# x in four loads with its norm ahead of the modulation, latent projection alternating with modulation weights, rotary key computed transposed

## The chip, the cores and the metric

The kernel runs as one program on the 8 cores of a Trainium2 chip (two dies, cores 0 to 3 and 4 to 7). Every core does the same instructions on its own 64 query tokens and reads the same weights from memory. The metric is device time in microseconds (us), of the slowest core. The engines of a core are PE (TensorE; PEld is its weight load), DVE (VectorE), ACT (ScalarE), POOL (GpSimd) and SP (SyncE, used here only to start transfers). Each has its own instruction stream, run in order; they are tied together by semaphores. Transfers started by SP, ACT and POOL go to queues of their own, which share the core's 16 DMA engines.

## The reference

One backbone layer on 512 latent tokens of width 2048 (batch 1) with 256 context tokens, in float32. What matters here is its beginning:

```python
mod = silu(c) @ w_ada + b_ada;  sh1, sc1, gt1, sh2, sc2, gt2 = split(mod, 6)   # modc likewise from c_ctx
h  = rms(x, g_pre_mix) * (1 + sc1) + sh1        # 512 latent tokens;  hc from ctx, with modc
qa, ka, va, cq, ckv, kpe, ga, gb = split_in(h @ w_in)                          # ka, va, ckv, kpe also of hc
kn, val = split(rms(ckv, mla_g_kv) @ w_kv_b);   kp = rope(kpe)                 # no rope for context keys
# A: neighbourhood attention (qa, ka, va)   B: latent attention (cq -> q, keys [kn, kp])
y = (sigmoid(ga) * (oa @ w_branch_a) + sigmoid(gb) * (ob @ w_branch_b)) @ w_out
x = x + gt1 * rms(y, g_post_mix);  h2 = rms(x, g_pre_ffn) * (1 + sc2) + sh2
x = x + gt2 * rms(peer(h2), g_post_ffn)          # 128 x 128 product-key choice, 128 expert rows of peer_u, peer_v per token
```

`rope` turns the pair (x1, x2) of the two 32-wide halves into (x1 cos - x2 sin, x1 sin + x2 cos).

## The kernel before, in words

**Layout.** Each core holds all 768 tokens transposed: `x_kv` has the 448 that its own neighbourhood attention needs (64 own, 128 band, 256 context), `x_rest` the other 320; both as 16 blocks `k` of 128 channels. fp32 matmuls stand in the trace as two records each.

**The weight ring.** All weights that PE multiplies by pass through a ring of three slots (`W_SLOTS`, up to 2 MB each) in the order of the list `UNITS`. SP (L230 to L234) starts the load of unit n as soon as unit n-3 is done (`unit_done`). The order before: 8 units `ada1` (2 MB each, the first modulation, sh1 and sc1), then four times (two `ada1`, one `ckv` of 0.5 MB), then the last four `ckv`, `kpe` (0.5 MB), 5 `ka` (1 MB), `qa` and `ka` in turn, `va` and `cq` in turn, and so on.

**The start.** SP loads `cvec`, x in two transfers (L226, L227), seven small constants, then the ring. ACT squares the 16 blocks of x (L296, L297) once all of x has landed, DVE adds them up (L493); PE sums over channels (L850, L851), behind its first four `ada1` units; ACT takes the root, DVE the reciprocal (L495) and scales the 16 blocks of x (L498, L499). PE multiplies `ada1` four units to a group (L813); each group gives the modulation of four blocks: ACT copies the rows (L306), PE transposes them (L823, `mod_columns`), DVE adds bias and gain (L507, L512), then DVE modulates the even blocks in place (L518) and ACT the odd ones (L311). A `ckv` unit (L842) multiplies two modulated blocks for all 768 tokens. `kpe` (L871) multiplies all tokens by the 64 columns of the rotary key, with tokens on the output's partitions, 6 chunks of 128; DVE applies the rotation (`rope`, L543 to L549), PE transposes the result (L903) and ACT copies it to `kpT`.

**The second modulation on DVE.** gt1, sh2 and sc2 need 48 MB of `w_ada`. They don't go through PE: POOL loads them in 48 steps of 1 MB (L258) into two buffers `a_raw`, and DVE multiplies each by one column of silu(c) and adds it to `acc` (L530, `ada2(u)`); a load waits until the step two before it has been added (`a_used`). POOL starts the first when `ada1` unit 15 is done (`ADA2_FROM`). DVE's stream has 16 of the steps (`ADA2_EARLY`) behind the last modulated block, then the reciprocal for the norm of `ckv` (L538), then the rotation, then the other 32.

**What hangs on it.** POOL's next instruction behind the 48 loads is the clearing of `qz` (L260), the zero-padded queries of the neighbourhood attention. ACT fills `qz` (L359) and only then copies the first half of the values out of PSUM (`v_copy(0)`, L348, L349); PE's fifth `va` unit (L926) writes that PSUM space and waits for the copy:

```python
for u in range(ADA2):                                  # POOL, L255 to L260
    if u >= A_SLOTS: pool.wait_ge(a_used, u - A_SLOTS + 1)
    pool.dma_start(M.a_raw[:, u % A_SLOTS, :], a["ada2"][u])...
pool.wait_ge(unit_done, done("kpe", 0))
pool.memset(M.qz[:, :, :, :], 0.0).then_inc(qz_zero, 1)
```

PE's order from there: `kpe`, `ka` 0 (L882), wait for the normed `ckv` (L323 on ACT), `ka` 1, transposes of `ckv`, `ka` 2 to 7 with four `qa` units (L800), four times `va` and `cq`, then the fifth `va`. After it come the rest of the values, the loads of bias and mask (L373, L374), both attentions, output projection, the query of the expert layer, and from about 860 us the expert rows.

## Time and profile before

| | us |
|---|---|
| median of 3 runs (their range) | 1281.17 (1280.33 to 1288.4) |
| span of the profiled execution, slowest core (core 5) | 1273.7 |
| spans of the eight cores | 1251.8 to 1273.7 |
| what the median has beyond that span | 7.5 |
| PE busy | 979.4 (77%) |
| DVE busy | 426.6 (33%) |
| ACT busy | 107.0 (8%) |
| POOL busy | 156.6 (12%) |
| bytes moved, mean rate | 376.13 MB, 295 GB/s |
| chain that ended last, by engine | DMA 60%, PE 26%, DVE 7% |

The span runs from the first to the last instruction of the profiled execution; no other time is given for that execution, so the runs' median is set beside it. PE is busy for most of the span, but the chain that ended last is mostly transfers: for the expert rows 25% of the span, for the loads of the second modulation 16%.

### The profile page before, as it was taken

Reading aid. Unit: us, or ns where it says so; the run is one execution under the profiler, and the core shown is the slowest. Engines: PE = TensorE matmul, PEld = TensorE weight load, DVE = VectorE, ACT = ScalarE, POOL = GpSimd, SP = SyncE. Lnnn points to the kernel's source line nnn. Section 1 sums busy time; section 2 is a strip of 40 time slices with the busy share of each in tenths; the row PEclk is TensorE's granted clock in tenths of the full one; section 3 lists DMA queues with packets and bytes.
Section 4 is the critical chain, followed back from the end, with each engine's and each line's share of the span. In section 5 each row is a group of like instructions: output and inputs, shape, how many; then the busy total and the mean of one; then the engine's idle time right before and its main releaser. Section 6 shows DMA issues by size and latency. Waiting matters only on the chain.

```text
span 1273.7 us, 9882 instructions; the slowest of 8 cores (1251.8 to 1273.7 us)
## 1 busy us (share of the span) xinstructions
PE 979.4 (77%) x4153; PEld 443.0 (35%) x4153; DVE 426.6 (33%) x708; ACT 107.0 (8%) x227; POOL 156.6 (12%) x191
## 2 busy tenths in 40 slices
PE   0569899899999099689989765766777777777774
PEld 0223337454433033235466222213333333333331
DVE  2370054543223311031312101365444343443333
ACT  1421001110000100122101002010000000000000
POOL 1000000100000000000000000005322322232310
PEclk9969999899999599889999997996998989998898
DMA  8998767789989767868666998888999999999996
GB/s 260 335 311 273 256 215 281 279 301 308 327 297 321 260 229 257 284 208 298 253 240 224 319 345 299 279 314 278 344 341 328 338 346 332 338 340 330 340 342 241
DMA packets 47261, 376.13 MB, mean 295 GB/s; under 512 B 5344, under 2 KB 10096, under 8 KB 12144
## 3 DMA queue, kind: packets, MB, share of 16 engines
q0 software_dynamic: 26528, 192.97, 44.1%
q1 hardware_dynamic: 20400, 181.63, 42.1%
q10 hardware_dynamic: 288, 0.88, 0.2%
q8 instruction: 33, 0.54, 0.2%
q14 instruction: 12, 0.10, 0.0%
HBM read 374.94 MB, written 0.52 MB: 295 GB/s over the span
## 4 chain that ended last, share of the span: by engine, by line
DMA 60%; PE 26%; DVE 7%; issue 2%; SPq 2%; ACT 1%; POOL 1%; ACTq 0%; POOLq 0%; DVEq 0%
DMA u<-peer_u,idx 25%; DMA a_raw<-ada 16%; PE ps L800 8%; DMA w<-ada 5%; DVE acc L530 4%; PE ps L926 4%; PE ps L842 4%; DMA w<-wo 3%; DMA v<-peer_v,idx 2%; DMA w<-wq 2%; PE ps L1047 2%; DMA mask<-mask 2%; DVE u L758 1%; DMA w<-ckv 1%; PE ps L1075 1%
## 5 line engine op out<-in xcount | busy, mean ns | idle before, releaser
L758 DVE SCALAR_TENSOR_TENSOR u<-u,ps 128x1024 f32<-128x1024 f32 x128 | 151.5, 1219 | 226.7 <-DMA u<-peer_u,idx 217.5
L1190 PE MATMUL ps<-h_hi,ident_r 128*128 128x512 f32 x256 | 124.7, 487 | 99.2 <-DVE u L758 95.8
L530 DVE SCALAR_TENSOR_TENSOR acc<-a_raw,c,acc 128x2048 f32<-128x2048 f32 x48 | 112.9, 2351 | 167.2 <-DMA a_raw<-ada 166.8
L1200 PE MATMUL ps<-v,wz 128*64 128x512 f32 x512 | 132.2, 638 | 6.9 <-DMA v<-peer_v,idx 6.8
L926 PE MATMUL ps<-w,x_kv 128*128 128x512 f32 x192 | 93.3, 623 | 32.3 <-ACT val_end L349 31.7
L1190 PEld LDWEIGHTS ps<-h_hi,ident_r 128*128 128x128 f32 x256 | 53.4, 208 | 182.6 <-DVE u L758 170.0
L1191 PE MATMUL ps<-h_lo,ident_r 128*128 128x512 f32 x256 | 112.6, 440 | 0.0
L882 PE MATMUL ps<-x_kv,w 128*128 128x448 f32 x256 | 100.2, 551 | 5.3 <-ACT ckv_tok L323 5.3
L270 POOL DMA_INDIRECT u<-peer_u,idx x64 | 60.0, 938 | 278.4 <-DVE idx L726 188.7
L813 PE MATMUL ps<-w,csilu 128*32 128x256 f32 x512 | 44.9, 514 | 55.8 <-DMA w<-ada 55.8
L800 PE MATMUL ps<-w,h_own 128*64 128x512 f32 (+1 forms) x384 | 85.0, 586 | 0.0
L270 POOL DMA_INDIRECT v<-peer_v,idx x64 | 60.0, 937 | 161.9 <-PE ps L1200 153.4
L258 POOL DMA_DIRECT2D a_raw<-ada x48 | 25.4, 529 | 406.5 <-DVE acc L530 266.0
L882 PEld LDWEIGHTS ps<-x_kv,w 128*128 128x128 f32 x256 | 49.1, 194 | 54.8 <-issue 54.0
L842 PE MATMUL ps<-w,x_kv 128*128 128x512 f32 (+1 forms) x128 | 61.9, 616 | 5.2 <-DMA w<-ckv 5.2
L926 PEld LDWEIGHTS ps<-w,x_kv 128*128 128x128 f32 x192 | 34.6, 193 | 78.0 <-issue 75.1
L1200 PEld LDWEIGHTS ps<-v,wz 128*64 128x64 f32 x512 | 34.7, 147 | 77.4 <-issue 77.4
L1191 PEld LDWEIGHTS ps<-h_lo,ident_r 128*128 128x128 f32 x256 | 55.0, 215 | 7.5
L842 PE MATMUL ps<-w,x_rest 128*128 128x512 f32 (+1 forms) x96 | 47.8, 618 | 0.0
L813 PEld LDWEIGHTS ps<-w,csilu 128*32 128x32 f32 x512 | 19.2, 139 | 79.7 <-issue 50.5
L800 PE MATMUL ps<-w,yT 128*64 128x512 f32 x128 | 32.6, 655 | 17.7 <-DMA w<-wo 17.7
L800 PEld LDWEIGHTS ps<-w,h_own 128*64 128x64 f32 x384 | 26.3, 138 | 50.4 <-issue 49.1
(244 smaller groups left out, 753.9 us busy)
## 6 DMA issues: line engine op xcount, KB each, us to landing
a_raw<-ada POOLq DMA_DIRECT2D x48, 1024.0 KB, 7.8
w<-ada SPq DMA_DIRECT2D x16, 2048.0 KB, 14.6
w<-gate SPq DMA_DIRECT2D x16, 2048.0 KB, 11.0
w<-wo SPq DMA_DIRECT2D x8, 2048.0 KB, 14.5
w<-wq SPq DMA_DIRECT2D x8, 2048.0 KB, 14.0
...
```

The costliest lines, as they stand in the source:

```text
L270: pool.indirect_dma_start(slots[t % len(slots)][:, :], None, a[src], bass.IndirectOffsetOnAxis(ap=M.idx[:, t:t + 1], axis=0)).then_inc(ld[ ...
L530: dve.scalar_tensor_tensor(M.acc[:, s, :], M.a_raw[:, u % A_SLOTS, :], M.c1[:, k:k + 1], M.acc[:, s, :], ALU.mult, ALU.add).then_inc(a_use ...
L758: dve.scalar_tensor_tensor(rows, rows, 1.0, psf[:, 512 * b:512 * b + 1024], ALU.mult, ALU.mult, accum_out=M.dots[:, t, j:j + 1]).then_inc( ...
L800: t = pe.matmul(ps[half(h), bank, 0:width], xT[:, k0 + k, :], w[:, k, h, :], start=first and k == 0, stop=last and k == n - 1)
L813: t = pe.matmul(ps[32 * q:32 * q + 32, 7, 0:256], M.csilu[:, 2 * k:2 * k + 32], w[:, kk, 256 * q:256 * q + 256], start=(k == 0), stop=(k = ...
L842: t = pe.matmul(ps[rows_of, c, :], x, w[:, i, :], start=(k == 0), stop=(k == KD - 1))
L882: t = pe.matmul(ps[:, K_BANKS[b % 2], 0:NKV], w[:, k, :], M.x_kv[:, k, :], start=(k == 0), stop=(k == KD - 1))
L926: pe.matmul(ps[:, 1 + c, :], M.x_kv[:, k, P * c:P * c + P], w[:, k - k0, :], start=(k == 0), stop=(k == KD - 1))
L1047: pe.matmul(out, M.q_abs[:, s, r, :], M.ckvT[:, r, t0:t1], start=(r == 0), stop=False)
L1190: pe.matmul(out, pick, M.h2_hi[:, j, :], start=True, stop=False)
L1191: last = pe.matmul(out, pick, M.h2_lo[:, j, :], start=False, stop=True)
L1200: last = pe.matmul(ps[half(h), j, :], M.wz[:, t, :], v_slot[t % V_SLOTS][:, at:at + 512], start=(t == 0), stop=(t == OWN - 1))
```

## The change

- **x in four loads.** x comes in four groups of four blocks, `x_kv` and `x_rest` of each, from two arrays that are contiguous per partition (runs of 7168 and 5120 bytes in place of 1792 and 1280). ACT squares each group as it lands. The seven constants, and the new tables `key_cos`, `key_sin` (0.23 MB each) and `swap`, are loaded from ACT's queue, ahead of ACT's first instruction.
- **Norm first.** PE sums the squares before its first `ada1` unit. DVE scales 12 blocks before the first group's modulation, and the last four behind it.
- **Order.** After the first four `ada1` units each group is: one `ada1`, one `ckv`, three `ada1`, one `ckv`, columns. Two `ckv` units and `kpe` are left at the end.
- **Second modulation.** POOL may start its loads when `ada1` unit 8 is done. DVE adds 2 steps ahead of the third group's modulation, 3 ahead of the fourth's, and 4 behind the last, 9 ahead of the reciprocal for `ckv`; 8 more between the copies of the rotary key and its rotation; then 31.
- **Rotary key.** `kpe` is computed with its 64 dimensions on the output's partitions: the 448 tokens of `x_kv` on partitions 0 to 63, the 320 of `x_rest` on 64 to 127. PE swaps the halves by one matmul with `swap`; DVE makes key * cos + swapped * sin. `kpT` then lies in two halves, and the scores and the queries' rotary part follow it (448 + 320 columns in place of 512 + 256). PE waits for `kpT` ahead of the first `va` unit, no longer ahead of the first `qa`.

The rest of the kernel is as before. The diff, cut:

```diff
-UNITS = [("ada1", i) for i in range(8)]
-for i in range(4):
-    UNITS += [("ada1", 8 + 2 * i), ("ada1", 9 + 2 * i), ("ckv", i)]
-UNITS += [("ckv", i) for i in range(4, 8)] + [("kpe", 0)]
+UNITS = [("ada1", i) for i in range(4)]
+for g in range(MOD_GROUPS - 1):
+    UNITS += [("ada1", 4 * g + 4), ("ckv", 2 * g), ("ada1", 4 * g + 5), ("ada1", 4 * g + 6), ("ada1", 4 * g + 7), ("ckv", 2 * g + 1)]
+UNITS += [("ckv", 6), ("ckv", 7), ("kpe", 0)]
...
-ADA2_EARLY = 16
-ADA2_FROM = 15
+ADA2_BY_GROUP = (0, 2, 3, 4)
+ADA2_EARLY = sum(ADA2_BY_GROUP)
+ADA2_KPE = 8
+ADA2_FROM = 8
...
-    kv_at = region(ckv_at, ("ckv_tok", [P, NCH, RANK], F32), ("ckvT", [P, NRC, TC], F32), ("kpT", [P, TC], F32))
+    kv_at = region(ckv_at, ("ckv_tok", [P, NCH, RANK], F32), ("ckvT", [P, NRC, TC], F32), ("kpT", [P, NKV], F32), ("kpT_end", [P, TC - NKV], F32))
...
-            sp.dma_start(M.x_kv[:, :, :], a["xT"][:, :, 0:NKV]).then_inc(x_ld, 16)
-            sp.dma_start(M.x_rest[:, :, :], a["xT"][:, :, NKV:TC]).then_inc(x_ld, 16)
-            for name in ("ident", "ones", "halves", "iota", "vecs", "own_rope", "key_rope"):
-                sp.dma_start(m[name][:], a[name]).then_inc(const_ld, 16)
+            for g in range(MOD_GROUPS):
+                ks = slice(4 * g, 4 * g + 4)
+                sp.dma_start(M.x_kv[:, ks, :], a["x_kvT"][:, ks, :]).then_inc(x_ld[g], 16)
+                sp.dma_start(M.x_rest[:, ks, :], a["x_restT"][:, ks, :]).then_inc(x_ld[g], 16)
...
+            pool.memset(M.kpe[:, :], 0.0).then_inc(kpe_zero, 1)
...
+            for name in ("ones", "ident", "vecs", "halves", "iota", "own_rope", "swap"):
+                act.dma_start(m[name][:], a[name]).then_inc(const_ld, 16)
+            for name in ("key_cos", "key_sin"):
+                act.dma_start(m[name][:, :], a[name]).then_inc(kt_ld, 16)
             act.wait_ge(c_ld, 16)
             act.activation(M.csig[:, :], M.cvec[:, :], ACT.Sigmoid).then_inc(csig_ok, 1)
 
-            act.wait_ge(x_ld, 32)
             for k in range(KD):
+                if k % 4 == 0:
+                    act.wait_ge(x_ld[k // 4], 32)
...
-            act.wait_ge(kp_t, 1)
-            act.activation(M.kpT[0:64, :], psf[0:64, 2560:2560 + TC], ACT.Copy).then_inc(kpT_ok, 1)
...
-            for k in range(KD):
-                dve.tensor_tensor(M.x_kv[:, k, :], M.x_kv[:, k, :], M.xrs[:, 0:NKV], ALU.mult)
-                dve.tensor_tensor(M.x_rest[:, k, :], M.x_rest[:, k, :], M.xrs[:, NKV:TC], ALU.mult).then_inc(xn_ok, 1)
+
+            def ada2(u):
+                k, s = u % KD, u // KD
+                dve.wait_ge(a_ld[u % A_SLOTS], 16 * (u // A_SLOTS + 1))
+                if u:
+                    dve.wait_ge(a_used, u)
+                dve.scalar_tensor_tensor(M.acc[:, s, :], M.a_raw[:, u % A_SLOTS, :], M.c1[:, k:k + 1], M.acc[:, s, :],
+                                         ALU.mult, ALU.add).then_inc(a_used, 1)
+
+            def x_normed(k0, k1):
+                for k in range(k0, k1):
+                    dve.tensor_tensor(M.x_kv[:, k, :], M.x_kv[:, k, :], M.xrs[:, 0:NKV], ALU.mult)
+                    dve.tensor_tensor(M.x_rest[:, k, :], M.x_rest[:, k, :], M.xrs[:, NKV:TC], ALU.mult).then_inc(xn_ok, 1)
+
             dve.wait_ge(const_ld, 16 * 7)
-            dve.wait_ge(xn_ok, KD)
+            dve.wait_ge(csilu_ok, 3)
+            dve.wait_ge(acc_ld, 16)
+            x_normed(0, 12)
+            taken = 0
             for g in range(MOD_GROUPS):
                 ks = slice(4 * g, 4 * g + 4)
+                if g == 1:
+                    x_normed(12, KD)
+                for u in range(taken, taken + ADA2_BY_GROUP[g - 1] if g else 0):
+                    ada2(u)
+                    taken += 1
+                dve.wait_ge(xn_ok, min(4 * g + 4, KD))
...
+            for u in range(taken, ADA2_EARLY):
                 ada2(u)
             dve.wait_ge(ckv_root_ok, 1)
...
             dve.wait_ge(unit_done, done("kpe", 0))
-            rope(M.kpe, ps[:, 6, 0:64 * NCH].rearrange("p (c n) -> p c n", n=64), [M.kpe_t[:, :, i, :] for i in range(2)],
-                 M.key_rope[:, 0], M.key_rope[:, 1], kpe_mul, 1, kpe_ok)
-            for u in range(ADA2_EARLY, ADA2):
+            dve.wait_ge(kpe_zero, 1)
+            dve.tensor_copy(M.kpe[half(0), :], ps[half(0), 6, 0:NKV])
+            dve.tensor_copy(M.kpe[half(1), 0:TC - NKV], ps[half(1), 6, 0:TC - NKV]).then_inc(kpe_ok, 1)
+            for u in range(ADA2_EARLY, ADA2_EARLY + ADA2_KPE):
+                ada2(u)
+            dve.wait_ge(kpe_ok, 1)
+            dve.wait_ge(kt_ld, 32)
+            dve.tensor_tensor(M.kpT[:, :], M.kpe[:, :], M.key_cos[:, :], ALU.mult)
+            dve.wait_ge(kp_t, 1)
+            dve.tensor_tensor(M.kpe_s[:, :], ps[:, 6, 0:NKV], M.key_sin[:, :], ALU.mult).then_inc(kp_mul, 1)
+            dve.wait_ge(kp_mul, 1)
+            dve.tensor_tensor(M.kpT[:, :], M.kpT[:, :], M.kpe_s[:, :], ALU.add).then_inc(kpT_ok, 1)
+            for u in range(ADA2_EARLY + ADA2_KPE, ADA2):
                 ada2(u)
...
+            def kpe_unit():
+
+                w = w_ready("kpe", 0).rearrange("p (k n) -> p k n", n=64)
+                for k in range(KD):
+                    pe.matmul(ps[half(0), 6, 0:NKV], w[:, k, :], M.x_kv[:, k, :], start=(k == 0), stop=(k == KD - 1))
+                    t = pe.matmul(ps[half(1), 6, 0:TC - NKV], w[:, k, :], M.x_rest[:, k, :], start=(k == 0), stop=(k == KD - 1))
+                t.then_inc(unit_done, 1)
+
             pe.wait_ge(sq_sum, KD + 1)
             pe.wait_ge(const_ld, 16 * 7)
             pe.matmul(ps[:, 2, :], M.ones[:, :], M.xsum[:, 0:512], start=True, stop=True)
             pe.matmul(ps[:, 3, 0:TC - 512], M.ones[:, :], M.xsum[:, 512:TC], start=True, stop=True).then_inc(ss_ok, 1)
+            pe.wait_ge(csilu_ok, 2)
+            for i in range(4):
+                ada1_unit(i)
             mod_columns(0)
-            for i in range(4, 8):
-                ada1_unit(i)
-            mod_columns(1)
             pe.wait_ge(xroot_ok, 1)
-            for i in range(4):
-                ada1_unit(8 + 2 * i)
-                ada1_unit(9 + 2 * i)
-                ckv_unit(i)
-                if i % 2:
-                    mod_columns(2 + i // 2)
-            for i in range(4, 8):
-                ckv_unit(i)
-
+            for g in range(MOD_GROUPS - 1):
+                ada1_unit(4 * g + 4)
+                ckv_unit(2 * g)
+                for i in range(5, 8):
+                    ada1_unit(4 * g + i)
+                ckv_unit(2 * g + 1)
+                mod_columns(g + 1)
+            ckv_unit(6)
+            ckv_unit(7)
             pe.wait_ge(mod1_ok, 2 * MOD_GROUPS)
-            w = w_ready("kpe", 0).rearrange("p (k n) -> p k n", n=64)
-            for c in range(NCH):
-                for k in range(KD):
-                    for rows_of, x in chunk(c, k):
-                        t = pe.matmul(ps[rows_of, 6, 64 * c:64 * c + 64], x, w[:, k, :], start=(k == 0), stop=(k == KD - 1))
-            t.then_inc(unit_done, 1)
+            kpe_unit()
...
-            for c in range(NCH):
-                t = pe.transpose(psf[0:64, 2560 + P * c:2560 + P * c + P], M.kpe[:, c, :], M.ident[:, :])
-            t.then_inc(kp_t, 1)
+            pe.matmul(ps[:, 6, 0:NKV], M.swap[:, :], M.kpe[:, :], start=True, stop=True).then_inc(kp_t, 1)
...
-            pe.wait_ge(kpT_ok, 1)
...
             pe.wait_ge(ckvT_ok, NRC)
+            pe.wait_ge(kpT_ok, 1)
...
-                t = pe.transpose(ps[0:64, 2, P * c:P * c + P], M.qpe[:, c, :], M.ident[:, :])
+                for h in range(2):
+                    t = pe.matmul(ps[half(h), 2, P * c:P * c + P], M.qpe[:, c, :], M.ident[:, :], start=True, stop=True)
...
-                    for t0, t1, b in ((0, 512, 0), (512, TC, 1)):
-                        out = ps[:, 2 * (s % 2) + b, 0:t1 - t0]
+                    for b, out, t0, t1 in ((0, ps[:, 2 * (s % 2), 64:512], 0, NKV), (1, ps[:, 2 * (s % 2) + 1, 0:TC - NKV], NKV, TC)):
                         for r in range(NRC):
                             pe.matmul(out, M.q_abs[:, s, r, :], M.ckvT[:, r, t0:t1], start=(r == 0), stop=False)
-                        t = pe.matmul(out, M.qpT[0:64, s, :], M.kpT[0:64, t0:t1], start=False, stop=True)
...
+        "swap": con(np.kron(np.eye(2), np.kron([[0, 1], [-1, 0]], np.eye(32)))).astype(np.float32),
...
+    xT = tokens.T.reshape(KD, P, TC).transpose(1, 0, 2)
+
+    def by_dim(table):
+
+        out = np.zeros((2, 2, 32, NKV), np.float32)
+        out[0], out[1, :, :, 0:TC - NKV] = table[0:NKV].T, table[NKV:TC].T
+        return out.reshape(P, NKV)
...
-        "xT": np.ascontiguousarray(tokens.T.reshape(KD, P, TC).transpose(1, 0, 2)),
+        "x_kvT": np.ascontiguousarray(xT[:, :, 0:NKV]), "x_restT": np.ascontiguousarray(xT[:, :, NKV:TC]),
...
-        "key_rope": np.ascontiguousarray(key_rope.reshape(2, NCH, P, 32).transpose(2, 0, 1, 3)),
+        "key_cos": by_dim(key_rope[0]), "key_sin": by_dim(key_rope[1]),
```

## Rows read from the trace of the kernel before

**Rows 1.** Chain of work that ended last, 425 to 446 us: start, us, what.

```profile
427.48 2.36 DVE acc L530
430.13 5.50 DMA a_raw<-ada
435.66 2.36 DVE acc L530
438.83 0.97 POOL qz L260
441.10 1.45 ACT val L348
442.97 3.75 PE ps L926 x4
```

**Rows 2.** Waits, 0 to 445 us: waiter, releaser: us in total, times, longest.

```profile
POOL a_raw L258 <- DVE acc L530: 266.0, 46, 18.7
DVE acc L530 <- DMA a_raw<-ada: 166.8, 44, 14.9
ACT qz L359 <- POOL qz L260: 92.4, 1, 92.4
PE ps L926 <- ACT val_end L349: 31.7, 1, 31.7
PE ps L882 <- ACT ckv_tok L323: 5.3, 1, 5.3
```

**Rows 3.** Line L530 by stretch: length, busy (count), clock, DMA share, GB/s.

```profile
160.00:224.20 64.20, 30.56 (x13) 1.00 0.72 253
224.20:411.30 187.10, 69.22 (x30) 0.98 0.89 305
411.30:438.80 27.50, 8.38 (x4) 0.55 0.84 287
```

**Rows 4.** DVE in order of time: start, us, instruction, [idle before, releaser].

```profile
225.46 2.35 DVE L530 SCALAR_TENSOR_TENSOR acc<-a_raw,c,acc 128x2048 f32<-128x2048 f32 x1 [1.54 <-DMA a_raw<-ada]
...
237.84 0.18 DVE L538 RECIPROCAL ckv_rs<-ckv_root 128x6 f32<-128x6 f32 x1
...
444.23 2.35 DVE L530 SCALAR_TENSOR_TENSOR acc<-a_raw,c,acc 128x2048 f32<-128x2048 f32 x1 [1.69 <-DMA a_raw<-ada]
```

**Rows 5.** DMA issues, 0 to 100 us: KB each, us to landing.

```profile
x_rest<-xT SPq DMA_DIRECT2D x1, 2560.0 KB, 25.3
```

**Rows 6.** Stretches: length, busy (count) of five engines, clock, DMA share, GB/s.

```profile
4.00:27.00 23.00, 0.00 (x0) 0.00 (x0) 1.99 (x2) 0.00 (x0) 2.64 (x2) 1.00 0.98 290
...
60.00:90.00 30.00, 17.28 (x156) 7.32 (x156) 23.97 (x49) 5.59 (x12) 0.00 (x0) 0.71 0.99 341
90.00:140.00 50.00, 45.04 (x257) 17.72 (x250) 3.37 (x12) 5.41 (x11) 0.00 (x0) 0.90 0.84 274
```

**Rows 7.** Chain that ended last, 20 to 165 us: first `ada1`, a whole `ckv` unit, odd blocks.

```profile
37.18 3.67 PE ps L813 x32
...
112.09 11.28 PE ps L842 x28
...
160.92 1.04 ACT x_kv L311 x2
```

**Rows 8.** PE in order of time; L842 is a `ckv` unit, L800 a `qa` unit.

```profile
130.63 5.08 PE L842 MATMUL ps<-w,x_kv 128*128 128x512 f32 x7 [2.72 <-DMA w<-ckv]
...
137.90 3.31 PE L842 MATMUL ps<-w,x_kv 128*128 128x512 f32 x7
...
311.56 3.65 PE L800 MATMUL ps<-w,h_own 128*64 128x512 f32 x16
```

**Rows 9.** The `kpe` unit, line L871: count: ns min/median/max, first and last start.

```profile
L871 PE MATMUL ps<-w,x_kv x128: 219/275/275, 204.2 to 216.8; 128*128 128x64 f32 x96, 128*64 128x64 f32 x32
...
L871 PE MATMUL ps<-w,x_rest x96: 222/275/323, 215.0 to 224.1; 128*128 128x64 f32 x64, 128*64 128x64 f32 x32
```

**Rows 10.** Core 1: line L530 by a stretch, and the clearing of `qz`.

```profile
218.40:403.50 185.10, 76.82 (x33) 0.83 0.87 304
...
L260 POOL MEMSET qz<- x1: 970/970/970, 403.5 to 403.5; 128x1024 f32 x1
```

More of the change, by code:

```diff
@@ L109, in build @@
                    ("nmax", [P, 16], F32), ("nraw", [P, 4], F32), ("rsum", [P, 16], F32), ("rinv", [P, 16], F32),
[L110 removed]
+                   ("own_rope", [P, 2, 32], F32), ("swap", [P, P], F32),
                    ("h_own", [P, KD, OWN], F32))
@@ L119, in build @@
     region(rest_at, ("x_rest", [P, KD, TC - NKV], F32))
-    region(kv_at, ("sq", [P, 2, TC], F32), ("xsum", [P, TC], F32), ("xroot", [P, TC], F32), ("xrs", [P, TC], F32),
+    assert kv_at + 16384 >= region(kv_at, ("sq", [P, 2, TC], F32), ("xsum", [P, TC], F32), ("xroot", [P, TC], F32), ("xrs", [P, TC], F32),
            ("mrow", [P, 256], F32))
-    region(kv_at + 4 * PAIRS * NKV, ("kpe", [P, NCH, 64], F32), ("kpe_t", [P, NCH, 2, 32], F32))
+    assert kv_at + 4 * PAIRS * NKV + 14336 >= region(
+        kv_at + 16384, ("kpe", [P, NKV], F32), ("kpe_s", [P, NKV], F32), ("key_cos", [P, NKV], F32), ("key_sin", [P, NKV], F32))
     region(rest_at, ("qz", [P, PAIRS, 2, OWN], F32), ("qa_sb", [P, 512], F32), ("cqn", [P, 384], F32), ("cqT", [P, 6, OWN], F32),
@@ L178, in build @@
     v_ld = [sem(f"v_rows_loaded{i}") for i in range(V_SLOTS)]
-    (c_ld, const_ld, x_ld, acc_zero, acc_ld, a_used, g2_ld, g2_used, na_ld, c_stage_ld, subk_ld, out_st) = (sem(n) for n in (
-        "c_loaded", "consts_loaded", "x_loaded", "sums_cleared", "sums_seeded", "ada2_added", "gate2_loaded", "gate2_added",
+    x_ld = [sem(f"x_loaded{g}") for g in range(MOD_GROUPS)]
+    (c_ld, const_ld, kt_ld, acc_zero, acc_ld, a_used, g2_ld, g2_used, na_ld, c_stage_ld, subk_ld, out_st) = (sem(n) for n in (
+        "c_loaded", "consts_loaded", "key_tables_loaded", "sums_cleared", "sums_seeded", "ada2_added", "gate2_loaded", "gate2_added",
         "na_inputs_loaded", "late_inputs_loaded", "subkeys_loaded", "out_stored"))
@@ L382, in _ @@
             act.wait_ge(qp_t, 1)
-            act.activation(M.qpT[0:64, :, :], ps[0:64, 2, :].rearrange("p (c n) -> p c n", n=P), ACT.Copy).then_inc(qpT_ok, 1)
+            act.activation(M.qpT[:, :, :], ps[:, 2, :].rearrange("p (c n) -> p c n", n=P), ACT.Copy).then_inc(qpT_ok, 1)
             gate_copy(0)
@@ L425, in _ @@
                         act.wait_ge(ml_t, s - 1)
-                    act.activation(M.ml_p[:, s % 2, :], psf[:, 1024 * (s % 2):1024 * (s % 2) + TC], ACT.Exp,
+                    act.activation(M.ml_p[:, s % 2, :], psf[:, 1024 * (s % 2) + 64:1024 * (s % 2) + 64 + TC], ACT.Exp,
                                    bias=M.nmax[:, 8 + s:9 + s], scale=MLA_SCALE, accum_out=M.rsum[:, 8 + s:9 + s]).then_inc(ml_exp, 1)
@@ L523, in _ @@
             dve.tensor_copy(M.h_own[:, :, :], M.x_kv[:, :, 0:OWN]).then_inc(h_own_ok, 1)
-            def ada2(u):
-                k, s = u % KD, u // KD
-                dve.wait_ge(a_ld[u % A_SLOTS], 16 * (u // A_SLOTS + 1))
-                if u:
-                    dve.wait_ge(a_used, u)
-                dve.scalar_tensor_tensor(M.acc[:, s, :], M.a_raw[:, u % A_SLOTS, :], M.c1[:, k:k + 1], M.acc[:, s, :],
-                                         ALU.mult, ALU.add).then_inc(a_used, 1)
-            dve.wait_ge(csilu_ok, 3)
-            dve.wait_ge(acc_ld, 16)
-            for u in range(ADA2_EARLY):
+            for u in range(taken, ADA2_EARLY):
                 ada2(u)
@@ L1043, in _ @@
                         pe.wait_ge(ml_exp, s - 1)
-                    for t0, t1, b in ((0, 512, 0), (512, TC, 1)):
-                        out = ps[:, 2 * (s % 2) + b, 0:t1 - t0]
+                    for b, out, t0, t1 in ((0, ps[:, 2 * (s % 2), 64:512], 0, NKV), (1, ps[:, 2 * (s % 2) + 1, 0:TC - NKV], NKV, TC)):
                         for r in range(NRC):
                             pe.matmul(out, M.q_abs[:, s, r, :], M.ckvT[:, r, t0:t1], start=(r == 0), stop=False)
-                        t = pe.matmul(out, M.qpT[0:64, s, :], M.kpT[0:64, t0:t1], start=False, stop=True)
+                        t = pe.matmul(out, M.qpT[half(b), s, :], M.kpT[half(b), 0:t1 - t0], start=False, stop=True)
                     t.then_inc(ml_s, 1)
```

12 lines of the change are left out of this document (4 added, 8 removed).

## The prediction

> **What bounds the kernel now.** I read four views, in this order. The chain of work that ended last, around 440 us, shows which wait ends last in the stage that is changed: a load into `a_raw`, its addition on DVE, the next load, again and again, then POOL's clearing of `qz` at 438.8, ACT's copy of the values, and at 443.0 PE's fifth `va` unit [rows 1]. The table of waits shows the price: PE stood idle 31.7 us there, all behind `qz`; ACT had waited 92.4 us for it; POOL's loads waited 266.0 us for DVE to free a buffer, and DVE 166.8 us for loads [rows 2]. The table of line L530 by stretches counts steps of the second modulation: 13 were begun by 224.2 us, where `kpe` ends, 30 more by 411.3, where PE has finished everything ahead of the fifth `va`, and three more by 438.0 (the last stretch's 4 counts one already running) [rows 1, 3]. So the time at which the stage ends is that of the 46th step, and PE's own path has 31.7 us of slack. The last view, other cores: on core 1 `qz` is cleared at 403.5 [rows 10], so the stream's pace differs between cores; the slowest core is the one timed.
>
> Behind 443 us the chain (rest of the values, bias and mask, attentions, expert rows) keeps its order, and every load of it starts on something that PE or DVE has done. I therefore let the end move with `qz`, 1 us for 1 us. The sum is made against the profiled span, 1273.7; the median of the runs, 1281.2, lies 7.5 above it, and I add that to every case.
>
> **The change part by part.**
>
> *x and constants.* x is 6.3 MB. From 4 to 27 us the engines were 98% busy but moved 290 GB/s; from 60 to 90 us 341 at 99% [rows 6]. With long runs at 341 those 23 us become 19.6. The tables add 0.33 MB, 1 us. Between 0 and 5 us are gained on x's landing at 27.2 (issued at 1.9, landed 25.3 us later [rows 5]); I take 3. ACT's nine issues ahead of its sigmoid delay silu(c) by some microseconds; the first `ada1` lands about 30 us later, which hides it.
>
> *Norm first.* DVE scales x some 30 us sooner, hidden behind `ada1` loads: the engines are 99% busy to 90 us [rows 6], so this gives earlier work to PE, not earlier weights. The first `ada1` unit starts near 34 in place of 37.2 [rows 7]; at 2.1 MB and 341 GB/s (6.2 us) a unit, `ada1` 0 to 4 and `ckv` 0 have landed at 60.
>
> *Alternation.* What must still land before `ada1` 15 can run: 11 `ada1` (23.1 MB), five `ckv` (2.6 MB), and, new, the `a_raw` loads that DVE's order allows by then: 2 added ahead of the third group, 3 ahead of the fourth, 2 in the buffers, 7 steps or 7.3 MB. Together 33.0 MB: 97 us at 341 GB/s, 120 us at the 274 of 90 to 140 us, where PE alternated as it now will [rows 6]. So `ada1` 15 lands between 157 and 180. I take 169, the middle: the three-slot ring again leaves gaps while PE is in a `ckv` unit, but the `a_raw` loads fill part of them. From there only PE counts: `ada1` 3.7, `ckv` 5 11.3 [rows 7] and 1.8 more for its slow start (below), columns and first modulated block about 2 (the odd block's three pieces start at 160.9, 0.7 after the columns [rows 7]), `ckv` 6 and 7 22.6: 210.4. That is 6 us behind the 204.2 at which `ckv` ends before [rows 9].
>
> *Rotary key.* `kpe` took from 204.2 to 224.2: 224 records of 64 columns [rows 9]. Now it is 16 pairs of 448 and 320 columns on the two halves of the output. A `qa` unit, likewise two halves of the output at a time, does four pairs of 512 columns (16 records) in 3.65 us, 0.91 us a pair [rows 8]. Scaled to 448 columns 0.80, times 16: 12.8 us, 7.2 saved. `kpe` ends at 223.2 (bounds 211 to 234, from the two rates). Swap, copies, rotation, the queries' rotary part and the 448/320 split of the scores are each within 1 us of what they replace, and lie beside PE's `ka` units or before a wait that is longer.
>
> *The wait for the normed `ckv`.* DVE did 16 steps ahead of the reciprocal, which ran at 237.8, and PE waited 5.3 us [rows 2, 4]; with 9 steps it runs at once. These 5.3 us, the 7.2 of `kpe` and 2 of a cold restart make PE arrive at the fifth `va` near 402 in place of 411. All of it is hidden: PE then waits longer for `qz`. If that cover were gone, they would count in full.
>
> *The second modulation.* Its first loads start some 50 us earlier, but DVE takes them in fixed places. Ahead of the end of `kpe` it adds only 9 and finds 2 more in the buffers: 11 landed. Before, at the same point, 13 were added, the next lands 1.3 us later [rows 3, 4] and another is under way: 14.2 in all. The change is 3.2 steps behind at the same point of PE's work (2.8 to 4.0). From there weights and steps are the same, and before it took 213.8 us for 33 steps, 6.5 each. An extra step costs at least its bytes, 1.05 MB at 341 GB/s, 3.1 us; at most that mean 6.5. It is appended at the end, where PE stands still, and there five steps start between 427.48 and 444.23 [rows 1, 4]: 4.2 us each, which I take. 3.2 x 4.2 = 13.4.
>
> Sum: `kpe` ends 1.0 earlier (223.2 against 224.2), DVE's two copies ahead of the next step 1.0, missing steps 13.4: `qz` 13.4 us later, at 452. Profiled span 1287.1, time 1294.6, forecast **1294**. Its own range, from the two ends of `kpe`: 1282 to 1306.
>
> **A rule against the change.** The `ckv` unit that had waited 2.7 us for its weights took 5.08 us for its first seven records and 3.31 for the same seven of its second block [rows 8]; from 60 to 90 us, where every `ada1` waits, the granted clock is 0.71, so part of the stretch at 1.2 GHz and part at 2.4 [rows 6]. A wait thus costs a `ckv` unit 1.8 us, as charged above. The Trainium skill (TensorE: Matmul & The Clock Gate, Loop structure matters more than you think) holds against loops in which each matmul waits for a transfer that their matmuls run cold. By the row the time is 1294; by that rule, held over whole `ckv` units, it is that of rival 4.
>
> **The rivals.**
>
> 1. *The stream runs faster on the slowest core (faster).* Core 1 did 32 steps in the 185.1 us to its `qz` at 403.5 (the 33 count one already running), 5.8 us each, beside the same weights [rows 10]; core 5 needed 6.5. At 5.8, 33 steps give back 23 us; with `kpe` ending 5 us sooner as well, `qz` moves by 13.4 - 23 - 5 = -15 us: 1266. At an unmoved `kpe` it decides from 5.7 us a step on. For it: cores differ that much already. Against: the change takes no bytes out of the stretch behind `kpe`, and has to fit 3 more steps in.
> 2. *The engines saturate (no change).* Everything lands at 341 GB/s to `ada1` 15, `kpe` ends at 211, and the 13 us gained there pay for the steps: +1.2, 1282. For: the engines did saturate from 60 to 90. Against: 274 as soon as `ckv` units came in between [rows 6].
> 3. *Loads collide (slower).* The `a_raw` loads from `ada1` 8 on take their share of the engines just when PE waits for `ada1` 9 to 15, and the ring's gaps stay: `kpe` ends at 234, +24.2, 1305.
> 4. *PE stays at the low clock in `ckv` units that follow a wait (slower).* Each of three would take 11.3 us more, 33.9, of which 1.8 is counted: 1326. The second half of the unit at 130.6 speaks against it [rows 8].
>
> That the order doesn't come out as written is no rival here: every place is a fixed wait.
>
> **How the numbers follow.** No change is within 1%, 12.8 us either way. Chances: forecast 0.54 (its range straddles +12.8: 0.29 slower, 0.25 same), rival 1 0.13, rival 2 0.15, rival 3 0.13, rival 4 0.05. Faster 0.13, same 0.40, slower 0.47. The range 1270 to 1308 leaves out most of rival 1, rival 4 and the far end of the unknown step price (4.0 steps at 6.5 us would give 1307 by itself).
>
> **What will show it.** Steps: squares begin near 10 us; first `ckv` near 62; `ckv` ends near 210 and `kpe` 13 us later; no wait for the normed `ckv`; 9 steps added by then; PE at the fifth `va` near 402, waiting some 50 us for `qz` at 452; the same distance from there to the end. I am wrong if `qz` is cleared before 438, or if PE doesn't wait for it, or if the stretch behind 443 grows or shrinks by itself.

## The result, and the profile after

The changed kernel takes 1302.12 us (median of 20 runs, 1293.68 to 1361.19), against 1285.05 for the kernel before (20 runs, the three of the table above among them): a ratio of 1.0127, 95% interval 1.0108 to 1.0146. It is slower, inside the predicted range and on the predicted side. Ratios here compare undisturbed runs only (in some runs one die's cores are granted a lower clock), so a ratio can differ from that of two medians. The profiled execution took 1302.42 us; its slowest core is now core 2, with a span of 1300.6 against 1273.7 on core 5. Lines have moved: L511 is the step of the second modulation (L530 before), L952 the `va` unit (L926), L870 the `ckv` unit, L877 and L878 the key's unit, L263 and L265 POOL's loads and its clearing of `qz`.

The page of the changed kernel: shares of the chain that ended last by engine, and the group of the `va` unit (busy, mean ns of one, idle before it, releaser).

```profile
DMA 56%; PE 35%; DVE 6%; issue 1%; ACT 1%; POOL 1%; SPq 0%; ACTq 0%; DVEq 0%
...
L952 PE MATMUL ps<-w,x_kv 128*128 128x512 f32 x192 | 92.4, 618 | 53.6 <-ACT val_end L357 53.2
```

Its waits from 0 to 480 us (waiter, releaser: us in total, times, longest), to be laid beside [rows 2]:

```profile
POOL a_raw L263 <- DVE acc L511: 330.0, 46, 26.9
DVE acc L511 <- DMA a_raw<-ada: 182.9, 39, 15.0
ACT qz L367 <- POOL qz L265: 113.9, 1, 113.9
...
PE ps L952 <- ACT val_end L357: 53.2, 1, 53.2
```

PE's one large wait in this stage has grown from 31.7 to 53.2 us, behind the same chain. POOL waits 64 us more for VectorE to free a buffer (its loads also start some 44 us sooner); its longest single wait rose from 18.7 to 26.9 us. The wait for the normed `ckv` (5.3 us before) is gone.

The chain that ended last, 446 to 465 us (start, us, what); the kernel before has the same links in [rows 1]:

```profile
456.22 2.36 DVE acc L511
458.86 0.53 POOL a_raw L263
459.39 0.97 POOL qz L265
...
460.45 0.59 ACT qz L367
...
461.67 1.45 ACT val L356
463.12 0.28 ACT val_end L357
...
463.54 2.05 PE ps L952 x2
```

PE reached the fifth `va` at 463.54 - 53.20 = 410.3 us and stood until 463.5. `qz` is cleared at 459.4, before at 438.8: 20.6 us later. From PE's restart to the end it is 1300.6 - 463.5 = 837.1 us, before 1273.7 - 443.0 = 830.7. So 20.6 of the 26.9 us between the two spans have been lost when PE restarts, and 6 come behind it.

Where the steps stayed, in VectorE's order of time (start, us, instruction, [idle before, releaser]):

```profile
211.74 2.35 DVE L511 SCALAR_TENSOR_TENSOR acc<-a_raw,c,acc 128x2048 f32<-128x2048 f32 x1 [1.44 <-DMA a_raw<-ada]
222.04 0.19 DVE L556 RECIPROCAL ckv_rs<-ckv_root 128x6 f32<-128x6 f32 x1 [7.96 <-ACT ckv_root L329]
230.28 0.62 DVE L571 COPY kpe<-ps 64x448 f32<-64x448 f32 x1 [8.05 <-PE ps L878]
230.91 0.49 DVE L572 COPY kpe<-ps 64x320 f32<-64x320 f32 x1
231.44 4.81 DVE L511 SCALAR_TENSOR_TENSOR acc<-a_raw,c,acc 128x2048 f32<-128x2048 f32 x2
```

The ninth step ends at 214.1. Then VectorE is idle for 8 us until ScalarE has the root, and 8 more until the key's unit is done, with two landed loads in the buffers that nobody adds: the two steps at 231.44 follow without a gap. POOL has no free buffer: behind the load that it issues at 214.4 us the next comes at 234.1. The weight ring has no free slot either, and from 222.3 to 230.2 us the DMA engines move 11 GB/s:

```profile
222.30:230.20 7.90, 7.90 (x42) 3.17 (x39) 0.00 (x0) 3.55 (x6) 0.00 (x0) 1.00 0.03 11
```

(Columns as in [rows 6].) The kernel before did 16 steps ahead of the same reciprocal, at 237.8 [rows 4].

### The profile page after: what moved, and what is told of

Read it like the earlier page. It is cut to its first block, busy times and chain, and to the rows that moved or that the text cites. A ratio compares the mean times of both kernels' runs of the same rounds, so it can differ in the third digit from the quotient of the medians.

```text
span 1300.6 us, 9594 instructions; the slowest of 8 cores (1276.2 to 1300.6 us)
## 1 busy us (share of the span) xinstructions
PE 984.1 (76%) x4001; PEld 430.3 (33%) x4001; DVE 425.6 (33%) x707; ACT 106.5 (8%) x226; POOL 157.5 (12%) x192
## 4 chain that ended last, share of the span: by engine, by line
DMA 56%; PE 35%; DVE 6%; issue 1%; ACT 1%; POOL 1%; SPq 0%; ACTq 0%; DVEq 0%
DMA u<-peer_u,idx 25%; DMA a_raw<-ada 11%; PE ps L828 8%; PE ps L870 7%; PE ps L952 4%; DMA w<-wo 3%; DMA w<-ada 3%; DMA v<-peer_v,idx 3%; PE ps L910 3%; DVE acc L511 3%; DMA w<-wq 2%; PE ps L841 2%; DMA x_rest<-x_restT 2%; PE ps L1073 2%; DMA mask<-mask 2%; DVE u L786 1%
## 5 line engine op out<-in xcount | busy, mean ns | idle before, releaser
L511 DVE SCALAR_TENSOR_TENSOR acc<-a_raw,c,acc 128x2048 f32<-128x2048 f32 x48 | 112.9, 2351 | 183.5 <-DMA a_raw<-ada 182.9
L952 PE MATMUL ps<-w,x_kv 128*128 128x512 f32 x192 | 92.4, 618 | 53.6 <-ACT val_end L357 53.2
L263 POOL DMA_DIRECT2D a_raw<-ada x48 | 25.5, 531 | 426.8 <-DVE acc L511 330.0
L952 PEld LDWEIGHTS ps<-w,x_kv 128*128 128x128 f32 x192 | 34.5, 193 | 99.1 <-issue 97.4
L870 PE MATMUL ps<-w,x_kv 128*128 128x512 f32 (+1 forms) x128 | 63.2, 626 | 1.9 <-DVE x_rest L546 1.8
L828 PE MATMUL ps<-w,yT 128*64 128x512 f32 x128 | 38.1, 750 | 13.0 <-DMA w<-wo 13.0
L870 PE MATMUL ps<-w,x_rest 128*128 128x512 f32 (+1 forms) x96 | 47.8, 618 | 0.0
L828 PE MATMUL ps<-w,h2T 128*64 128x512 f32 x128 | 37.0, 741 | 5.1 <-DMA w<-wq 5.1
## 6 DMA issues: line engine op xcount, KB each, us to landing
w<-qa SPq DMA_DIRECT2D x4, 2048.0 KB, 12.8
```

The costliest lines, as they stand in the source:

```text
L511: dve.scalar_tensor_tensor(M.acc[:, s, :], M.a_raw[:, u % A_SLOTS, :], M.c1[:, k:k + 1], M.acc[:, s, :], ALU.mult, ALU.add).then_inc(a_use ...
L828: t = pe.matmul(ps[half(h), bank, 0:width], xT[:, k0 + k, :], w[:, k, h, :], start=first and k == 0, stop=last and k == n - 1)
L870: t = pe.matmul(ps[rows_of, c, :], x, w[:, i, :], start=(k == 0), stop=(k == KD - 1))
L952: pe.matmul(ps[:, 1 + c, :], M.x_kv[:, k, P * c:P * c + P], w[:, k - k0, :], start=(k == 0), stop=(k == KD - 1))
```

## The experiments

Twelve kernels, each timed against the kernel before on the same chip; that kernel ran in 1271 to 1273 us there, while the changed kernel was timed beside a median of 1285. The changed kernel was not run again on those chips, and the kernel before was not profiled there: its row below is from the first chip, and each row is one execution. So the ratio of one of its variants may differ from 1.0127 by about a per cent without any cause in the kernel, and between such variants I go by traces first.

This table has, for runs with the old clearing of `qz`, what the traces show over all eight cores: the mean number of steps begun by 224 and by 275 us, the mean time at which ScalarE starts to fill `qz`, and PE's wait for it.

| kernel | steps by 224 us | by 275 us | `qz` filled, us | PE's wait, us | ratio |
|---|---|---|---|---|---|
| before | 14.0 | 23.8 | 424.9 | none on four cores, 26 to 35 on four | 1 |
| key_eight | 14.1 | 24.4 | 429.6 | 19 to 30 | 0.9962 |
| after_steps | 11.8 | 21.1 | 441.4 | 33 to 44 | 1.0016 |
| before_fewer | 10.4 | 20.1 | 446.9 | 40 to 54 | 1.0114 |
| after_late | 9.4 | 18.8 | 448.2 | 55 to 65 | 1.0087 |
| changed kernel | 9.1 | 18.9 | 456.8 | 50 to 59 | 1.0127 |
| key_alone | 13.9 | 17.8 | 457.6 | 47 to 56 | 1.021 |
| after_const | 9.2 | 17.8 | 457.6 | 43 to 55 | 1.0247 |
| order_alone | 9.0 | 17.9 | 458.9 | 47 to 57 | 1.0291 |

Fewer steps by 275 us, later `qz`, with small exceptions among neighbours, whatever took the steps away. Between the ends of the table, (458.9 - 424.9) / (23.8 - 17.9) = 5.8 us a step. On the two profiled cores the count by 275 us is 23 before and 19 after (length, busy (count), clock, DMA share, GB/s):

```profile
0.00:275.00 275.00, 54.08 (x23) 0.94 0.82 277
0.00:275.00 275.00, 43.40 (x19) 0.90 0.79 261
```

**Take the link away: after_qz, before_qz.** `qz` is cleared among the loads (ahead of row block 12, and of 17 in the kernel before), not behind all 48.

```diff
             for u in range(ADA2):
+                if u == 12:
+                    pool.wait_ge(unit_done, done("kpe", 0))
+                    pool.memset(M.qz[:, :, :, :], 0.0).then_inc(qz_zero, 1)
                 if u >= A_SLOTS:
                     pool.wait_ge(a_used, u - A_SLOTS + 1)
                 pool.dma_start(M.a_raw[:, u % A_SLOTS, :], a["ada2"][u]).then_inc(a_ld[u % A_SLOTS], 16)
-            pool.wait_ge(unit_done, done("kpe", 0))
-            pool.memset(M.qz[:, :, :, :], 0.0).then_inc(qz_zero, 1)
```

> The changed kernel with POOL's clearing of qz moved from behind the 48 loads of the second modulation to ahead of the 13th, right behind kpe. Theory (the end of the stage is set by the 46th step through qz): PE's fifth va starts when PE arrives, near 410, and no longer waits 53 us; the next wait is then the queries' norm on DVE, which stands behind all 48 steps and two more in DVE's order (near 480 us): some 18 us less than the changed kernel, about 1284. Rival (the late kpe sets the end, the 46th step only coincides): no change, 1302.

> The kernel before with the same move, ahead of the 18th load. Theory: PE's 31.7 us wait goes, the next wait is again the queries' norm on DVE behind the stream, near 465 in place of 480: 10 to 16 us less, about 1270. Rival (the stream does not set the end before the change): no change, 1283.

Measured: after_qz 1.0061 (0.9997 to 1.0124), before_qz 0.9928 (0.9876 to 0.9980). PE's waits in after_qz:

```profile
PE ps L1001 <- ACT cqn L376: 40.2, 1, 40.2
PE ps L1038 <- DVE na_p L617: 13.0, 1, 13.0
```

and in before_qz:

```profile
PE ps L975 <- ACT cqn L368: 27.1, 1, 27.1
```

The wait for `val_end` is gone on every core; another took its place, for the queries' norm, of 35.6 to 45.6 us by core in after_qz and 11.4 to 29.8 in before_qz. That norm stands on VectorE behind the same 48 steps. `qz` was the first link that the late steps pull on, not the only one. The gain was overrated for after_qz (1.0061 is some 8 us below the changed kernel's 1.0127, where 18 were expected, and its interval nearly reaches 1.0127) and a little for before_qz (9 us, where 10 to 16 were expected).

**Give the steps back: after_steps.** Four more steps ahead of the reciprocal.

```diff
-ADA2_BY_GROUP = (0, 2, 3, 4)
+ADA2_BY_GROUP = (0, 2, 3, 8)
```

> The changed kernel with 13 in place of 9 steps added ahead of the end of kpe (8 in place of 4 behind the last modulated block). Theory (missing steps are what the change costs): 3 to 4 steps more by the end of kpe, at 4.2 us each, 10 to 16 us less than the changed kernel, about 1288; kpe itself ends where it did, near 230. Rival (the late end of kpe alone costs it): no change, 1302.

Measured: 1.0016 (0.9937 to 1.0095). `qz` comes 15.4 us sooner on the mean than in the changed kernel, and PE's wait on the slowest core is now

```profile
PE ps L952 <- ACT val_end L357: 42.6, 1, 42.6
```

This is what the theory of the missing steps gives, with the new order untouched. The interval is wide, though, and PE still waits on all eight cores.

**Take the loads out of the `ckv` units' way: after_late.** The loads start behind the last `ada1` unit; all nine early steps come behind the last group.

```diff
-ADA2_BY_GROUP = (0, 2, 3, 4)
+ADA2_BY_GROUP = (0, 0, 0, 9)
...
-ADA2_FROM = 8
+ADA2_FROM = 15
```

> The changed kernel with the loads of the second modulation started behind ada1 15 as before, and all 9 early steps behind the last modulated block. Theory of colliding loads (the early a_raw loads hold up ada1 9 to 15): kpe ends 8 to 15 us sooner, near 218, 9 steps are added by about then, and the time falls by some 8 us, to 1294. Rival (the gaps of the three-slot ring alone make kpe late): kpe still ends near 230 and the time stays at 1302 or above.

Measured: 1.0087 (1.0031 to 1.0143). PE's wait on the slowest core:

```profile
PE ps L952 <- ACT val_end L357: 64.9, 1, 64.9
```

The key's unit there (count: ns min/median/max, first and last start):

```profile
L877 PE MATMUL ps<-x_kv,w x32: 539/539/590, 203.8 to 215.5; 128*64 128x448 f32 x32
```

and in the changed kernel:

```profile
L877 PE MATMUL ps<-x_kv,w x32: 539/539/590, 218.0 to 229.7; 128*64 128x448 f32 x32
```

Without the early loads the key's unit starts 14 us sooner on these two cores (15 on the mean of eight); its copies come 6 us sooner on the mean of eight (221.6 against 227.6), where VectorE's ninth step holds them back. So the early loads do slow the stretch that they were put beside, as rival 3 has it: from 60 to 220 us PE waits 21.6 us for `ada1` weights in after_late and 30.0 in the changed kernel, and 1.8 for modulated blocks in both; where the rest of the 14 us goes was not separated. What PE gains is again spent waiting: up to 65 us. That the time is below the changed kernel's is not shown: the ratios lie 0.4% apart, on two chips.

**The same loss in the kernel before: before_fewer.**

```diff
-ADA2_EARLY = 16
+ADA2_EARLY = 12
...
-            pool.wait_ge(unit_done, done("ada1", ADA2_FROM))
+            pool.wait_ge(unit_done, done("ckv", 4))
```

> The kernel before, untouched but for its second modulation: the loads start when the fifth `ckv` unit is done (about 175 us instead of 147.5), and 12 of the 48 steps, not 16, stand ahead of the latent norm. By the end of `kpe` near 224 us some 9 steps are done, as in the changed kernel, instead of 13. Theory (the missing steps alone make the loss): `qz` comes 12 to 18 us later than in the kernel before, TensorE waits 40 to 55 us for it, on every core, and the time rises by 9 to 16 us: ratio 1.007 to 1.013. Rival (the steps catch up, or the emptier queues let TensorE's weights come sooner, and the changed kernel's loss lies elsewhere): ratio 0.998 to 1.004.

Measured: 1.0114 (1.0066 to 1.0162); `qz` 22 us later than in the profile of the kernel before, PE waiting on all eight cores, on the slowest

```profile
PE ps L926 <- ACT val_end L349: 40.0, 1, 40.0
```

Nothing but the start and the places of these steps was touched, `kpe` ends when it did (219.9 us on the mean, 220.0 before), and the kernel before loses about as much as the change did. The rival of steps that catch up falls.

**The parts one by one: order_alone, key_alone, key_eight.** order_alone has everything but the transposed key with its tables and the eight steps behind its copies (ScalarE also issues the constants behind its first instruction there, not ahead of it):

```diff
             dve.wait_ge(unit_done, done("kpe", 0))
-            dve.wait_ge(kpe_zero, 1)
-            dve.tensor_copy(M.kpe[half(0), :], ps[half(0), 6, 0:NKV])
...
+            rope(M.kpe, ps[:, 6, 0:64 * NCH].rearrange("p (c n) -> p c n", n=64), [M.kpe_t[:, :, i, :] for i in range(2)],
+                 M.key_rope[:, 0], M.key_rope[:, 1], kpe_mul, 1, kpe_ok)
```

> The changed kernel with the rotary key as in the kernel before (token-wise, some 20 us of TensorE, transposed afterwards); x in four loads, the norm first in order, the alternation of the weights and the second modulation's steps (2, 3 and 4 by groups) are those of the changed kernel. Theory: the order carries the whole loss, the key none, since `qz` hides it: ratio 1.009 to 1.018, TensorE's wait for `qz` some 7 us shorter than in the changed kernel. Rival: the transposed key carries part of it: ratio below 1.006.

Measured: 1.0291 (1.0252 to 1.0329), above the range. PE's wait on the slowest core:

```profile
PE ps L938 <- ACT val_end L354: 57.2, 1, 57.2
```

and VectorE behind the ninth step there, in order of time:

```profile
220.49 0.19 DVE L553 RECIPROCAL ckv_rs<-ckv_root 128x6 f32<-128x6 f32 x1 [9.70 <-ACT ckv_root L324]
236.51 0.36 DVE L558 TENSOR_TENSOR kpe_t<-ps,key_rope 128x192 f32<-128x192 f32 x1 [15.83 <-PE ps L883]
```

The order carries the loss. The longer key unit is not hidden here, as I had said: with nine steps in front of it, VectorE stands 15.8 us for it instead of 8.1, and a step more is missing by 275 us. `qz` comes only 2 us later than in the changed kernel, though, on the mean, and 9 on the slowest core (469.4 against 460.4); why the ratio is 1.6% higher the trace can't say: the profiled execution took 1295.82 us, the other four compared 1306 to 1313.

key_alone is the other half: the transposed key in the old order, with x in two loads of contiguous rows and the constants behind them.

```diff
-ADA2_KPE = 8
+ADA2_KPE = 0
```

> The kernel before with the transposed rotary key alone (its unit with `x` as the moving operand, the swap product, the tables by dimension); x in two loads, the norm in front of everything, the order of the weights and the 16 early steps are those of before. Theory of the prediction: the unit takes 12 to 13 us instead of about 20, but the second modulation's steps set `qz`, and with it the end, so that on cores that wait for `qz` the wait grows by the 7 us: ratio 0.995 to 1.002. Rival: TensorE's own time sets the end, 7 us less, ratio 0.993 to 0.996, and the waits for `qz` stay as they were.

Measured: 1.021 (1.0129 to 1.0291), a miss of both theories. VectorE's waits:

```profile
DVE acc L509 <- DMA a_raw<-ada: 160.9, 42, 12.4
...
DVE kpe_s L575 <- PE ps L929: 31.5, 1, 31.5
```

I had left no steps between the copy of the key and its rotation. PE makes the swap product some 30 us later, behind `ka` units, and VectorE stood there; from 224 to 275 us it did 3.9 steps instead of 9.8. It loses its steps in another place than the changed kernel, and by 275 us is a step behind it. key_eight puts the change's eight steps back in that place (`ADA2_KPE = 8`).

> The run key_alone again, with 8 of the second modulation's steps between the copy of the key out of PSUM and its rotation, as the changed kernel has them; in key_alone VectorE stood 31.5 us for the swap product there, and with it the stream of loads. Theory: the wait goes, `qz` comes when it did in the kernel before, and the 7 us that the key's unit saves are hidden behind `qz`: ratio 0.995 to 1.003, and TensorE waits some 7 us longer for `qz`. Rival: TensorE's 7 us come through: 0.992 to 0.995. Second rival: the transposed key costs by itself (ratio above 1.006).

Measured: 0.9962 (0.9936 to 0.9988): the theory's range, but the interval reaches into the rival's. PE waits 19 to 30 us on all cores, on the slowest

```profile
PE ps L951 <- ACT val_end L355: 22.0, 1, 22.0
```

Cores that did not wait before now do, so part of the key's 7 us is hidden; the last core fills `qz` at 436.5, against 439.9 in the first profile of the kernel before, which agrees with the 4.8 us gained (1270.9 x 0.0038). Why it is sooner there was not separated.

**The constants' queue: after_const.**

```diff
             for g in range(MOD_GROUPS):
                 ks = slice(4 * g, 4 * g + 4)
...
+            for name in ("ones", "ident", "vecs", "halves", "iota", "own_rope", "swap"):
+                sp.dma_start(m[name][:], a[name]).then_inc(const_ld, 16)
...
-            for name in ("ones", "ident", "vecs", "halves", "iota", "own_rope", "swap"):
-                act.dma_start(m[name][:], a[name]).then_inc(const_ld, 16)
```

> The changed kernel with the constants and the key's tables on SP's queue behind the eight loads of x, not on ScalarE's beside them. Theory: in the changed kernel the small pieces of ScalarE's queue took turns with x's pieces, and that is why x landed at about 29 us though its loads start as before: here the last x load lands at 22 to 26 us, the first unit of the first modulation starts 2 to 5 us sooner than 37.0, ratio up to 0.004 below that of the changed kernel. Rival: x is limited by what the 16 DMA engines move with the weights' loads beside it: it lands at 27 to 30 us, first unit at 36 to 38 us, time unchanged.

Measured: 1.0247 (1.0191 to 1.0302). ScalarE's first square of the last group waits for the last x load, and PE's first `ada1` unit for its weights; in order of time in after_const

```profile
24.63 0.58 ACT L306 ACTIVATE sq<-x_kv 128x448 f32<-128x448 f32 x1 [0.78 <-DMA x_rest<-x_restT]
...
35.32 3.64 PE L841 MATMUL ps<-w,csilu 128*32 128x256 f32 x32 [2.60 <-DMA w<-ada]
```

and in the changed kernel

```profile
28.99 0.58 ACT L306 ACTIVATE sq<-x_kv 128x448 f32<-128x448 f32 x1 [2.30 <-DMA x_rest<-x_restT]
...
37.01 3.34 PE L841 MATMUL ps<-w,csilu 128*32 128x256 f32 x32
```

x lands 4.4 us sooner, the theory's figure, but the first `ada1` unit starts only 1.7 us sooner, since its weights land at 35.3. The time shows no gain: a miss, at 1.2% above the changed kernel. The ratio is no clean test of the start, though. In the profiled execution the granted clock from 180 to 218 us was 0.74 to 0.78 on cores 2 to 5, so part of the stretch at 1.2 GHz. On core 3, the slowest, the key's unit starts at 227.8 us there and `qz` is filled at 475.3:

```profile
180.00:218.00 38.00, 35.83 (x98) 0.75 0.42 141
```

(Columns: length, PE busy (count), clock, DMA share, GB/s.) On the other four cores the clock was 1.00 (2.4 GHz), and `qz` was filled at 440 to 456 us, 447 on the mean, 10 us sooner than in the changed kernel. What lowered the clock, and whether the edit has to do with it, is open.

**The next link too: after_links, before_links, key_links.** On top of the cleared `qz`, the queries' norm goes among the steps: behind `ada2(40)` and `ada2(43)` in after_links, behind `ada2(43)` and `ada2(46)` in before_links, ahead of these two in key_links, which is shown:

```diff
             for u in range(ADA2_EARLY, ADA2):
+                if u == 43:
+                    dve.wait_ge(root_ok, 1)
+                    dve.reciprocal(M.rs[:, 0:1], M.root[:, 0:1]).then_inc(rs_ok, 1)
+                if u == 46:
+                    dve.wait_ge(cq_t, 1)
+                    dve.tensor_tensor(M.cqT[:, :, :].rearrange("p (h c) t -> p h c t", h=2),
...
                 ada2(u)
```

> The changed kernel with `qz` cleared ahead of the load of row block 12 (as in the run after_qz) and the two VectorE instructions of the queries' norm (the reciprocal of `rs` and the scaling into `cqT`) put among the 48 steps of the second modulation, ahead of steps 40 and 43, instead of behind all of them. Theory: after_qz gained only some 8 us because TensorE, freed of `qz`, ran into the norm that stood behind the same 48 steps (35.6 to 45.6 us of waiting for `cqn`). The steps run at about 6.2 us each here, so the norm comes 8 steps, about 50 us, sooner: the wait for `cqn` falls below 10 us on every core, and the end comes 15 to 40 us before that of after_qz, at 0.975 to 0.995 of the kernel before. Rival: the end hangs on the 48 steps by another road (the second modulation's rows) or on the weights' stream, so a third wait takes the place of `cqn`: within 5 us of after_qz, ratio 1.002 to 1.010.

> The same two edits made to the kernel before: `qz` cleared ahead of the load of row block 17, the queries' norm ahead of steps 43 and 46. Theory: before_qz left waits for `cqn` of 11.4 to 29.8 us by core; they go, and the end comes 8 to 25 us before that of before_qz: ratio 0.972 to 0.988 of the kernel before. Rival (the weights' stream or the 48 steps set the end by another road): ratio 0.990 to 0.996, as before_qz, with the wait under another name.

> key_eight with the two edits of before_links (`qz` cleared ahead of the load of row block 17, the queries' norm ahead of steps 43 and 46). before_links ran in 1250.67 and 1246.44 us, against about 1270 for the kernel before on the same chip, and TensorE waits there for weights and small things only. Theory: without the wait for `qz` TensorE's own time sets the end, so the key's 7 us come through: 1240 to 1246 us, ratio 0.975 to 0.981, below both kernels and below before_links. Rival: the weights' stream sets the end from 420 us on, and the 7 us go into waits for `va`: ratio 0.981 to 0.986.

after_links: 1.0013 (0.9963 to 1.0063): the rival, more nearly than the theory. PE's wait on the slowest core:

```profile
PE ps L1022 <- DVE qpe L567: 23.0, 1, 23.0
```

`cqn` is free, and a third link holds: the queries' rotation, which VectorE does behind the 48 steps and the first chunks of the second gate. The 48th step of that core ends at 497.3.

before_links has two runs to compare, 1250.67 and 1246.44 us, and no interval; about 0.983 of the kernel before, as the theory has it. PE's waits on the slowest core (the first is 11 to 18 us on the others):

```profile
PE ps L1013 <- DVE na_p L591: 8.5, 1, 8.5
PE ps L941 <- issue: 5.4, 1, 5.4
PE ps L995 <- DVE qpe L549: 5.1, 1, 5.1
```

key_links (key_eight with the two edits) beats both kernels: 0.9785 (0.9739 to 0.9832), four runs of 1244.87 to 1254.99 us. PE's waits on the slowest core:

```profile
PE ps L1022 <- DVE qpe L564: 10.6, 1, 10.6
PE ps L1040 <- DVE na_p L616: 4.6, 1, 4.6
PE ps L954 <- DMA w<-va: 2.8, 2, 1.6
```

The theory said 0.975 to 0.981, the rival 0.981 to 0.986; the estimate lies with the theory, the interval reaches into the rival's. That the key's 7 us come through once `qz` no longer hides them is likely, not shown. What is shown is that the gain lies in the two links behind the 48 steps (key_eight, without the two edits, is at 0.9962); the new order was not needed for it.

## Why the prediction was right, point by point

The forecast was +12.8 us on a median of 1281.2; measured is +17.1 on one of 1285.05. The path was right: more slack for PE, fewer steps, a later `qz`, the end shifted with it. `qz` came 20.6 us later on the profiled cores, where the sum has 13.4; the term of the sum that was mis-sized is the alternation.

- **x and constants, -3: missed.** x landed at 29.0, not near 24, and 4 to 27 us moved 290 GB/s as before:

```profile
4.00:27.00 23.00, 0.00 (x0) 0.00 (x0) 11.72 (x15) 12.41 (x26) 3.06 (x3) 1.00 0.93 290
...
60.00:90.00 30.00, 22.41 (x159) 9.37 (x158) 6.17 (x17) 3.44 (x7) 0.00 (x0) 0.84 0.83 266
90.00:140.00 50.00, 37.26 (x192) 14.22 (x190) 7.14 (x11) 3.44 (x7) 2.16 (x4) 0.82 0.82 269
```

  (columns as in [rows 6]). The long runs do help once the small loads are out of the way: 24.6 in after_const, 25.1 in key_eight. The loss of 3 us carried no weight, as the `ada1` loads set the pace.
- **Alternation: too hopeful by 7 to 8 us.** First `ckv` at 64.3 (forecast 62), the last ends at 218 (210), `kpe` at 230.2 (223.2): 6.0 us later than before, not 1.0 earlier. I had taken the middle of 274 and 341 GB/s; the rows above show 266 and 269, below the low end. I had also counted five `ckv` loads ahead of `ada1` 15, where the new list has four; with four the forecast would have been 1 to 2 us more hopeful still. Rival 3's mechanism, loads beside waiting `ada1` units, did part of that (after_late). By `qz`, +20.6, the run lies between the forecast (+13.4) and rival 3 (+24.2).
- **Rotary key: right.** 218.0 to 230.2 us, 12.2 against 12.8 forecast.
- **The wait for the normed `ckv` and PE's slack: right in kind.** The wait went; PE arrived at 410, not 402, and waited 53 us where "some 50" was forecast.
- **The second modulation: right mechanism; the price holds on two cores only.** Nine steps ahead of `kpe` and two loads in the buffers, as forecast. In the sum's own terms, on the profiled cores: `kpe` ends 6.0 us later, the two copies ahead of the next step take 1.2, and 13.4 of the 20.6 us are left for the 3.2 missing steps, the forecast's 4.2 each. The other runs show a higher price. In before_fewer, where `kpe` is not moved, 3.6 fewer steps by 224 us put `qz` 22.0 us later on the mean, 6.1 a step, near the bound of 6.5. (The 5.8 a step of the table, counted by 275 us, takes in what a later `kpe` costs.) And the mean over the eight cores moved 31.9 us, not 20.6: the slowest core before was the one that filled `qz` last (439.9; 424.9 on the mean). All this is one execution of each kernel. That the 13.4 came out between the two slowest cores is in part luck.
- **Rigid end: nearly.** 6 us were added behind 443. On the four cores that waited for `val_end` in both profiles, the time from that copy to the end is 3 us shorter on core 5 and 5, 9 and 12 us longer on cores 3, 4 and 2, 6 longer on the mean; why was not separated.
- **Rivals.** Faster streams on the slowest core (rival 1) did not come: `qz` is later on all eight cores. Saturation (rival 2) did not: 0.82 to 0.83 DMA share. The low clock (rival 4) came in part, at a small price: from 140 to 180 us the granted clock was 0.87 on the slowest core, so part of that stretch at 1.2 GHz, against 1.00 before; but the key's unit began at 218, not 30 us later. The three `ckv` units that stood right behind a waiting `ada1` unit took 4.1 to 4.6 us for their first seven records and 3.31 for the same seven of their second block; no unit on that core ran slow throughout. One of them:

```profile
133.02 3.64 PE L841 MATMUL ps<-w,csilu 128*32 128x256 f32 x32 [5.73 <-DMA w<-ada]
136.59 4.55 PE L870 MATMUL ps<-w,x_kv 128*128 128x512 f32 x7
...
143.32 3.31 PE L870 MATMUL ps<-w,x_kv 128*128 128x512 f32 x7
```
